# Expert rows turned group by group, with another order of their splits

**Profile.** How to read it: one execution, slowest core, us unless ns; L and a number is a source line. 1 busy time by engine, 2 the same in 40 slices (tenths; PEclk the granted TensorE clock), 3 DMA queues, 4 the chain that set the end, 5 groups by cost and what they waited for, 6 DMA issues and landing times.

```text
span 2418.8 us, 52274 instructions
## 1 busy us (share of the span) xinstructions
PE 2324.4 (96%) x22135; PEld 2169.7 (90%) x22135; DVE 1899.7 (79%) x2187; ACT 1714.1 (71%) x2414; POOL 285.6 (12%) x221
## 2 busy tenths in 40 slices
PE   8999999989799499999999999999999999999997
PEld 5778888877587499999999999999999999999997
DVE  5626666436523898999989999899999998999986
ACT  7324444356532488888888888888888888888885
POOL 3322121233210000000000000000000000000000
PEclk9999999999899699999999999999999999999999
DMA  4112111232233699999999999999999999999993
GB/s 130 35 63 85 46 47 43 81 121 72 91 118 116 250 335 369 367 353 367 361 356 379 354 367 363 351 383 348 367 367 352 380 350 365 370 352 369 362 353 132
DMA packets 337373, 633.05 MB, mean 262 GB/s; under 512 B 12653, under 2 KB 66061, under 8 KB 337013
## 3 DMA queue, kind: packets, MB, share of 16 engines
q1 hardware_dynamic: 329476, 611.47, 71.0%
q0 software_dynamic: 7664, 18.25, 3.7%
HBM read 603.72 MB, written 25.89 MB: 260 GB/s over the span
## 4 chain that ended last, share of the span: by engine, by line
PE 89%; DVE 4%; issue 4%; ACT 2%; DMA 1%; POOL 1%; POOLq 0%; ACTq 0%; DVEq 0%
PE ps L1970 40%; PE ps L1994 20%; PE ps L646 5%; PE ps L1641 4%; PE ps L668 4%; PE ps L740 4%; PE ps L1269 3%; PE ps L717 2%; PE ps L1253 2%; PE ps L685 1%; PE ps L2006 1%; PE ps L704 1%; PE ps L1663 1%; PE ps L1945 1%; POOL w_lo L547 0%
## 5 line engine op out<-in xcount | busy, mean ns | idle before, releaser
L2128 DVE TENSOR_TENSOR wlo<-raw,whi 128x2048 bf16<-128x2048 f32 (+1 forms) x436 | 962.8, 2221 | 50.7 <-ACT whi L2034 46.7
L2034 ACT ACTIVATE whi<-raw 128x2048 fp32r<-128x2048 f32 (+1 forms) x436 | 804.9, 1859 | 35.2 <-PE ps L1994 35.2
L1970 PE MATMUL ps<-xx,whi 128*128 128x264 f32 x4512 | 594.4, 287 | 4.6 <-DVE xx L2179 4.6
L1970 PEld LDWEIGHTS ps<-xx,whi 128*128 128x128 f32 x4512 | 560.2, 189 | 4.8 <-DVE xx L2179 4.8
L1994 PE MATMUL ps<-hx,whi 128*128 128x264 f32 x2256 | 300.7, 288 | 0.0
L1970 PE MATMUL ps<-xb,wlo 128*128 128x132 bf16 x4512 | 297.1, 220 | 0.0
L1994 PEld LDWEIGHTS ps<-hx,whi 128*128 128x128 f32 x2256 | 281.9, 188 | 0.0
L1970 PEld LDWEIGHTS ps<-xb,wlo 128*128 128x128 bf16 x4512 | 266.8, 97 | 7.2
L2128 DVE TENSOR_TENSOR wlo_last<-raw,whi_last 128x2048 bf16<-128x2048 f32 (+1 forms) x108 | 240.3, 2225 | 11.2 <-ACT whi_last L2034 10.8
L2044 ACT ACTIVATE low<-ps 128x264 f32<-128x264 f32 x352 | 137.8, 392 | 114.5 <-PE ps L1970 104.5
L2034 ACT ACTIVATE whi_last<-raw 128x2048 fp32r<-128x2048 f32 (+1 forms) x108 | 201.3, 1864 | 8.7 <-PE ps L1994 8.7
(11 more groups left out here) (242 smaller groups left out, 3544.8 us busy)
## 6 DMA issues: line engine op xcount, KB each, us to landing
raw<-in_w_gate SPq DMA_DIRECT2D x80, 2048.0 KB, 13.2
raw<-in_w_up SPq DMA_DIRECT2D x80, 2048.0 KB, 10.9
raw<-in_w_down SPq DMA_DIRECT2D x64, 2048.0 KB, 11.1
raw<-in_w_down SPq DMA_DIRECT2D x32, 1536.0 KB, 8.5
raw<-in_w_gate SPq DMA_DIRECT2D x16, 1024.0 KB, 9.4
raw<-in_w_up SPq DMA_DIRECT2D x16, 1024.0 KB, 11.9
vw<-in_w_in SPq DMA_DIRECT2D x28, 256.0 KB, 2.9
w<-in_w_in SPq DMA_DIRECT2D x12, 512.0 KB, 5.3
```

Source lines behind the costliest of these rows:

```text
L1970: mm = pe.matmul(banks(b + i)[:, 0:width], w[:, k, i * P:(i + 1) * P], x[:, k], start=(first and k == 0), stop=(not first and k == KD - 1) ...
L2034: nc.scalar.activation(shaped(whi[n % R_SPLIT], u), unit_raw(raw, ex, u), ACT.Copy).then_inc(hi_ready, 1)
L2128: nc.vector.tensor_tensor(shaped(wlo[n % R_SPLIT], u), unit_raw(raw, ex, u), shaped(whi[n % R_SPLIT], u).bitcast(F32), ALU.subtract).then_ ...
```

**Starting point.**

| what | us |
|---|---|
| median of 3 runs | 2423.65 |
| lowest and highest run | 2422.94, 2424.41 |
| span of the profiled execution | 2418.8 |
| TensorE busy | 2324.4 (96%) |
| VectorE busy | 1899.7 (79%) |
| ScalarE busy | 1714.1 (71%) |
| GpSimd busy | 285.6 (12%) |
| share of TensorE in the chain that ended last | 89% |

**Computes.**

```python
def _expert_choice_moe(h, w_router, w_gate, w_up, w_down):
    ...
    aff = jax.nn.softmax((xt @ w_router).astype(jnp.float32), axis=-1)
    cap = max(1, CAP_FACTOR * T // N_EXPERTS)          # 66
    gate, idx = lax.top_k(aff.T, cap)

    def expert(args):
        ids, wg, wu, wd = args
        xg = xt[ids]                                   # 66 x 1024 of each group
        return (jax.nn.silu(xg @ wg) * (xg @ wu)) @ wd # 1024 -> 2816 -> 1024

    ye = lax.map(expert, (idx, w_gate, w_up, w_down))
    ye = ye * gate[..., None].astype(ye.dtype)
    ...
```

**Modification.** The gather of each group gets a semaphore of its own, and TensorE turns one group's eight blocks, then the other's, waiting for each group alone. ScalarE copies both pieces of the high parts first and tells of each; then it copies the smaller piece of `xb`, waits until VectorE has the low parts of the larger piece, and copies the larger piece of `xb`. VectorE waits for the first high piece alone, and for the smaller `xb` piece before its second subtraction. TensorE waits for `xb` at the first matmul that reads it. For the first expert the row low parts stand before the fourth weight low part on VectorE. All but the last holds for all 16 experts.

```diff
@@ gathers
-xn_rows, ...).then_inc(xg_loaded, 16)
+xn_rows, ...).then_inc(xg_loaded[g], 16)
@@ tensor: turn_rows(ex)
-            pe.wait_ge(xg_loaded, 32 * ex + 32)
...
-            for k in range(KD):
-                for g in range(G):
+            for g in range(G):
+                pe.wait_ge(xg_loaded[g], 16 * ex + 16)
+                for k in range(KD):
@@ tensor: up(ex, u)
-                pe.wait_ge(xl_ready, ex + 1)
+                pe.wait_ge(xl_ready, 2 * ex + 2)
...
+                if t == 0 and kind == 0 and part == 0:
+                    pe.wait_ge(xb_ready, 2 * ex + 2)
@@ tensor: down(ex, u)
-                    pe.wait_ge(xl_ready, ex + 2)
+                    pe.wait_ge(xl_ready, 2 * ex + 4)
+                    pe.wait_ge(xb_ready, 2 * ex + 4)
@@ scalar: split_rows(ex)
-            for t in (xx, xb):
-                nc.scalar.activation(t[:, 0:6, 0:C2]..., two, ACT.Copy)
-                last = nc.scalar.activation(t[:, 6:8, 0:C2], one, ACT.Copy)
-            last.then_inc(xh_ready, 1)
+            nc.scalar.activation(xx[:, 0:6, 0:C2]..., two, ACT.Copy).then_inc(xh_ready, 1)
+            nc.scalar.activation(xx[:, 6:8, 0:C2], one, ACT.Copy).then_inc(xh_ready, 1)
+            nc.scalar.activation(xb[:, 6:8, 0:C2], one, ACT.Copy).then_inc(xb_ready, 1)
+            act.wait_ge(xl_ready, 2 * ex + 1)
+            nc.scalar.activation(xb[:, 0:6, 0:C2]..., two, ACT.Copy).then_inc(xb_ready, 1)
@@ vector: split_rows(ex)
-            dve.wait_ge(xh_ready, ex + 1)
+            dve.wait_ge(xh_ready, 2 * ex + 1)
             nc.vector.tensor_tensor(xx[:, 0:6, C2:2 * C2]..., two, xx[:, 0:6, 0:C2]...,
-                                    ALU.subtract)
+                                    ALU.subtract).then_inc(xl_ready, 1)
+            dve.wait_ge(xb_ready, 2 * ex + 1)
             nc.vector.tensor_tensor(xx[:, 6:8, C2:2 * C2], one, xx[:, 6:8, 0:C2]..., ALU.subtract).then_inc(xl_ready, 1)
@@ vector: start of the experts
         for n in range(4):
+            if n == 3:
+                split_rows(0)
             split_low(n)
             ahead = n + 1
-        split_rows(0)
```

More of the change, by code:

```diff
@@ L1838, in experts @@
     aT_done, ranked, lists_done, lists_ready = (sem(s) for s in "affT_done ranked lists_done lists_ready".split())
-    xg_loaded, xT_done, xh_ready, xl_ready = (sem(s) for s in "xg_loaded xgT_done xh_ready xl_ready".split())
+    xT_done, xh_ready, xl_ready, xb_ready = (sem(s) for s in "xgT_done xh_ready xl_ready xb_ready".split())
+    xg_loaded = [sem(f"xg_loaded{g}") for g in range(G)]
     xg_issued = sem("xg_issued")
@@ L1902, in fetch @@
                 nc.gpsimd.indirect_dma_start(xg[:, g, :], None, xn_rows,
-                                             bass.IndirectOffsetOnAxis(ap=idxT[:, g, ex:ex + 1], axis=0)).then_inc(xg_loaded, 16)
+                                             bass.IndirectOffsetOnAxis(ap=idxT[:, g, ex:ex + 1], axis=0)).then_inc(xg_loaded[g], 16)
             if ex == 0:
@@ L2066, in split_rows @@
             one = banks(b + 2)[:, 0:2 * C2].rearrange("p (k n) -> p k n", k=2)
-            for t in (xx, xb):
-                nc.scalar.activation(t[:, 0:6, 0:C2].rearrange("p (b k) n -> p b k n", b=2), two, ACT.Copy)
-                last = nc.scalar.activation(t[:, 6:8, 0:C2], one, ACT.Copy)
-            last.then_inc(xh_ready, 1)
+            nc.scalar.activation(xx[:, 0:6, 0:C2].rearrange("p (b k) n -> p b k n", b=2), two, ACT.Copy).then_inc(xh_ready, 1)
+            nc.scalar.activation(xx[:, 6:8, 0:C2], one, ACT.Copy).then_inc(xh_ready, 1)
+            nc.scalar.activation(xb[:, 6:8, 0:C2], one, ACT.Copy).then_inc(xb_ready, 1)
+            act.wait_ge(xl_ready, 2 * ex + 1)
+            nc.scalar.activation(xb[:, 0:6, 0:C2].rearrange("p (b k) n -> p b k n", b=2), two, ACT.Copy).then_inc(xb_ready, 1)
         def copy_ylow(ex, dg):
@@ L2177, in split_rows @@
             nc.vector.tensor_tensor(xx[:, 0:6, C2:2 * C2].rearrange("p (b k) n -> p b k n", b=2), two,
-                                    xx[:, 0:6, 0:C2].bitcast(F32).rearrange("p (b k) n -> p b k n", b=2), ALU.subtract)
+                                    xx[:, 0:6, 0:C2].bitcast(F32).rearrange("p (b k) n -> p b k n", b=2),
+                                    ALU.subtract).then_inc(xl_ready, 1)
+            dve.wait_ge(xb_ready, 2 * ex + 1)
             nc.vector.tensor_tensor(xx[:, 6:8, C2:2 * C2], one, xx[:, 6:8, 0:C2].bitcast(F32),
```

**After the run.** Run time stayed within half a per cent, up by 0.5%.

The changed kernel is slower: a median of 2435.64 us in 4 runs (2432.93 to 2438.32), against 2424.03 us for the kernel before in the same comparison. The ratio is 1.005, with a 95% interval from 1.0036 to 1.0064, or about 9 to 16 us.

What follows compares the result with a forecast made beforehand. The prediction took TensorE to bound the expert stage, busy for all 1178.00 us of the long stretch. A 2.1 us gain at the first expert, with little or no wait in the other fifteen, gave 2421.6 us, between 2419.3 and 2424.6.

Steps and rivals of the forecast that it cites:

- TensorE bounds the experts, so only the start can gain: Expert stage: TensorE is busy for all 1178.00 us, so gain only at the first expert, loss where TensorE waits later.
- The term: First expert's start: fourth weight low part moved behind the rows, first weight matmul at about 820.6, gain 2.1 us.
- what the stop does where it stands: Later experts: ScalarE's next weight high part some 3 us late, VectorE's two low parts end near 1004.9 and 1007.1.
- I expect little or no wait: Later experts: low parts wanted at 1006.69 and about 1 us later, roughly half a microsecond left, so TensorE hardly waits.
- the way to the other side: Rival, fifteen later experts: short margin costs 0.6 us each, 9 us less 2.1, about 2430.5 us; slower by over 0.2%: 0.11.

**Why the prediction was wrong.**

The forecast was 2421.6 us with a range of 2419.3 to 2424.6 us; the kernel took 2435.64 us. The gain was forecast rightly and the loss was missed.

**The main cause.** In each of the fifteen later experts ScalarE now stops for 2.7 us until VectorE has subtracted the larger piece of the rows, and this stop alone costs the kernel some 15 us. With the stop alone put into the kernel before, it took 2437.69 us against 2422.82 us; with the stop taken out of the later experts of the changed kernel, and VectorE starting there after all the copies, it took 2418.76 us. TensorE's weight loads waited for the first sum of the next expert 15 times, 14.2 us in all, in the changed kernel and not at all before.

**Right: TensorE bounds the experts, so only the start can gain.** The start gained 2.2 us, where 2.1 us were forecast: from the token lists to the first weight matmul it took 13.31 us before and 11.11 us after. The term was built from VectorE's list (three weight low parts at 2.22 us each instead of four, then the rows), and that was what set it. It came out alike, 11.10 us, in the two kernels that keep the new start and take the stop out or move it.

**Right: what the stop does where it stands.** The forecast had ScalarE some 3 us late and VectorE's next two low parts ready just before their use, with about half a microsecond left. In the second expert, the one that the forecast had read, VectorE idled 2.36 us after the change, and the two matmul groups that use those low parts came without a wait. That step was sized well.

**Wrong: "I expect little or no wait", read from those two units alone.** The forecast compared the late low parts with the next use and took a fitting pair for the end of the matter. But VectorE has an ordered list: what it lost must be made up in later idle time or is handed on. In the trace before, VectorE's idle time between there and the end of that expert was two waits for a weight high part `whi`, of 0.40 and 0.63 us:

```profile
1015.61 2.29 DVE L2128 TENSOR_TENSOR wlo_last<-raw,whi_last 128x2048 bf16<-128x2048 f32 x1 [0.40 <-ACT whi_last L2034]
...
1018.53 4.49 DVE L2128 TENSOR_TENSOR wlo<-raw,whi 128x2048 bf16<-128x2048 f32 x2 [0.63 <-ACT whi L2034]
...
1020.71 2.10 PE L1970 MATMUL ps<-xx,whi 128*128 128x264 f32 x16
...
1025.76 0.42 DVE L2157 TENSOR_TENSOR gs<-ps,low 128x264 f32<-128x264 f32 x1
...
1026.53 2.12 PE L1970 MATMUL ps<-xx,whi 128*128 128x264 f32 x16
```

After the change they are gone:

```profile
1019.35 2.28 DVE L2133 TENSOR_TENSOR wlo_last<-raw,whi_last 128x2048 bf16<-128x2048 f32 x1
...
1021.55 4.48 DVE L2133 TENSOR_TENSOR wlo<-raw,whi 128x2048 bf16<-128x2048 f32 x2
```

Measured by starts against TensorE's matmuls, VectorE was 2.44 us later than before at the first of the two low parts. At the first sum `gs` of the next expert it was still 1.14 us later: it began 5.05 us after that expert's first matmul before the change, and 6.19 us after it (1028.78 against 1022.59) with it. Those two waits were all the slack there was. The kernel before had the sum done at 1026.18 us, and TensorE wrote the same PSUM banks again from 1026.53 us, a margin of 0.35 us. So about 0.8 us should show at this matmul, and 0.69 us of idle time did (0.91 us at its weight load).

**Wrong in its place, and too small: the way to the other side.** The forecast's own rival, a short margin in most experts, was put at 0.6 us in each of fifteen, 9 us, at the low parts of the units of the down product. It came to 2430.5 us, nearer than the forecast, but not by the way that the loss took. The runs show 0.95 us in each, 14.2 us, at the first sum of the next expert. The chance given to it, 0.11, rested on the same short look. The sum closes: 2.2 us gained at the start, and 14.4 us lost from the first weight matmul to the start of the last output turning, is 12.2 us more in the profiled executions; the medians lie 11.6 us apart.

**What the stop is for.** VectorE and ScalarE both read the turned rows from the same PSUM banks, and the change lets VectorE in between ScalarE's copies. The Trainium skill, "PSUM — Partial Sum Buffer", section "PSUM bank collisions raise a hardware error", says that two engines must not be in one bank and quadrant together, two readers included, so some order between them is needed; no run here shows what would happen without one. Two orders that do not leave VectorE without its next weight high part cost nothing that can be seen: with all four copies ahead of VectorE the kernel took 2418.76 us, and with the wait behind ScalarE's next weight high part, where ScalarE still stood idle for 0.92 us, 2420.05 us.

**What to carry to other kernels.**

When a change makes a helping engine stop, follow its lost time down that engine's ordered list, to the next place where the bounding engine needs something from it with the least margin, and not only to the next use; here 2.4 us lost by VectorE passed two uses without harm and cost 0.95 us twenty microseconds later. A reordering that helps the first of sixteen repetitions can be confined to that one: in the others the stop had only its price, and without it there the kernel took 2418.76 us. A wait for another engine can go behind the next independent instruction of the engine that waits, above all where another engine needs that instruction's result: here one step later in ScalarE's list took the loss away (2420.05 us).

**What the runs showed of the hardware.**

TensorE began its first weight matmul at 0.50 of the full clock, the lower of its two levels (1.2 GHz of 2.4), in every profile, after the turning of the rows and a pause of 3 to 5 us. How long it stayed there differed. In the windows view in stretches of one microsecond the kernel before, whose first matmul began at 822.76, leaves the lower level within the second of these lines,

```profile
826.00:827.00 1.00, 1.00 (x8) 0.89 (x8) 0.00 (x0) 0.00 (x0) 0.00 (x0) 0.50 1.06 391
827.00:828.00 1.00, 1.00 (x17) 1.00 (x15) 0.00 (x0) 0.00 (x0) 0.00 (x0) 0.78 1.05 389
```

and the changed kernel, whose first matmul began at 824.12, within the second of these:

```profile
826.00:827.00 1.00, 1.00 (x7) 1.00 (x6) 0.84 (x2) 0.38 (x1) 0.00 (x0) 0.50 1.05 412
827.00:828.00 1.00, 1.00 (x10) 0.96 (x10) 1.00 (x1) 0.00 (x0) 0.00 (x0) 0.68 1.04 395
```

A mean of 0.78 is 0.44 us at 0.50 and the rest at 1.00, so the rise came 4.7 us after the first matmul in the one and, read the same way, 3.5 us after it in the other. With ScalarE's wait for VectorE taken out of the later experts it was 3.7 us, with that wait one step later 3.5 us, and with that wait alone in the kernel before, whose start is the old one, 5.4 us. The three kernels with the new start had the shorter pause before the matmul (3.1 to 3.4 us against 4.7 us) and the earlier rise; five single profiles do not settle that the one makes the other.

Sixteen of these matmuls took 3.8 to 3.9 us at the lower level and 2.1 us at the full one, so a microsecond less at the lower level is worth about 0.45 us, an estimate from these two figures. That accounts for most of the small differences in the stretch from the first matmul to the start of the last output turning: with the wait taken out it was 0.4 us shorter than before, and with the wait alone in the kernel before it was 15.4 us longer, 1.0 us more than in the changed kernel, though the weight loads' waits for the first sum `gs` were alike (14.3 and 14.2 us). By the same estimate the 14.4 us of the changed kernel hold a gain of about 0.5 us from its earlier rise, so that its stop alone cost nearer 15 us, as the same stop did when put into the kernel before (2437.69 against 2422.82 us).
